# Streaming encoder trunk: rounds of key turning spread over the feed-forward, order of the value transfers, copy of the turned probabilities in two parts

## The diff under test

The eight rounds of key turning go to chunks 1, 3, 5, 7 and 9 of the first product (they were in chunks 1 to 8) and to units 1, 5 and 9 of the second. In both attention layers the small copy of new values is issued before the load of cached values, and the store of the values (1.5 MB) goes behind the loop of rounds. In layer 3 the copy to `pT_s` is made in two parts, columns 0 to 127 and 128 to 383; the product with the first block of values waits for the first part alone, and its result goes to another PSUM bank (4, except in the last round), since ScalarE still reads bank 6.

```diff
+TURN_UP = {1: 0, 3: 1, 5: 2, 7: 3, 9: 4}
+TURN_DOWN = {1: 5, 5: 6, 9: 7}
...
-            "new_zero": 1,
+            "new_zero": 1, "s_pT_ev": 4 * DB,
...
+        def out_bank(i, n):
+
+            return KT_BANKS if i == AHEAD and n < HEADS - 1 else SPT_BANK
...
                         act.wait_ge(*at(f["s_pT"], n))
-                        nc.scalar.activation(pT_s[:, (n - 1) % 2, :], ps[:, SPT_BANK, 0:T], ACT.Copy).then_inc(f["s_pT_ev"][0], 1)
+                        for lo, hi in ((0, P), (P, T)) if i == AHEAD else ((0, T),):
+                            nc.scalar.activation(pT_s[:, (n - 1) % 2, lo:hi], ps[:, SPT_BANK, lo:hi], ACT.Copy).then_inc(
+                                f["s_pT_ev"][0], 2 - (i == AHEAD))
...
                 for u in range(done, split_at):
                     w_lo_of(start + u + RING)
+                    if n == 2 * AHEAD - 1 and u in TURN_DOWN:
+                        turn_keys_ahead(TURN_DOWN[u])
...
-                    if i + 1 == AHEAD and 1 <= c <= DB:
-                        turn_keys_ahead(c - 1)
+                    if i + 1 == AHEAD and c in TURN_UP:
+                        turn_keys_ahead(TURN_UP[c])
...
-                        V.scalar_tensor_tensor(out=x_s[:, m % 2, :], in0=ps[:, SPT_BANK, T:T + P], scalar=rcp[:, m % 2, 2:3],
+                        V.scalar_tensor_tensor(out=x_s[:, m % 2, :], in0=ps[:, out_bank(i, m), T:T + P], scalar=rcp[:, m % 2, 2:3],
...
                 load_new(1)
-                store(1, f["stored"], fox_v_prompt, fox_v_sample)
                 for n in range(KV, 2 * DB + KV):
...
                     pool.wait_ge(*at(f["s_o"], n - KV + 1))
+                    if n - KV + 2 < 2 * DB:
+                        load_new(n - KV + 2)
                     if n < 2 * DB:
                         load_v(n)
-                    if n - KV + 2 < 2 * DB:
-                        load_new(n - KV + 2)
+                store(1, f["stored"], fox_v_prompt, fox_v_sample)
...
-                    pe.wait_ge(*at(f["s_pT_ev"], n + 1))
                     for a in range(3):
+                        if a < 2:
+                            pe.wait_ge(*at(f["s_pT_ev"], 2 * n + (1 + a if out_bank(i, n) != SPT_BANK else 2)))
                         for g in range(4):
...
-                            last = mm(ps[32 * g:32 * g + 32, SPT_BANK, T:T + P], pT_s[:, n % 2, a * P + 32 * g:a * P + 32 * g + 32], v,
+                            last = mm(ps[32 * g:32 * g + 32, out_bank(i, n), T:T + P], pT_s[:, n % 2, a * P + 32 * g:a * P + 32 * g + 32], v,
```

More of the change, by code:

```diff
@@ L296, in trunk_program @@
             "o": KD, "oT_hi": KD, "oT_lo": KD, **{f"{w}{n}": 16 * len(range(n, 2 * DB, m)) for w, m in (("k", KV), ("v", KV), ("n", 2)) for n in range(m)},
-            "new_zero": 1,
+            "new_zero": 1, "s_pT_ev": 4 * DB,
             **{k: 2 * DB for k in ("ktr", "kt_a", "kt_d", "s_scores", "s_nmax", "s_exp",
-                                   "s_pT", "s_pT_ev", "s_o", "s_x", "s_xT", "s_hi", "s_lo")},
+                                   "s_pT", "s_o", "s_x", "s_xT", "s_hi", "s_lo")},
             "kstored": 16 * 2,
```

## What the kernel has to compute

```python
def swiglu_ffn(x, w_in, w_out):
    a, u = jnp.split(x @ w_in, 2, axis=-1)
    return (jax.nn.silu(a) * u) @ w_out

def fox_sample(x, cache_k, cache_v, cache_lf, w_in, b_f, w_out):
    B, T, _ = x.shape
    P = cache_k.shape[1]                                    # 256 cached rows
    q, k, v, lf = fox_project(x, w_in, b_f)
    k_all = jnp.concatenate([cache_k.astype(k.dtype), k], axis=1)
    v_all = jnp.concatenate([cache_v.astype(v.dtype), v], axis=1)
    c = jnp.cumsum(jnp.concatenate([cache_lf.astype(jnp.float32), lf], axis=1), axis=1)
    kpos = jnp.arange(P + T)
    o = fox_attend(q, k_all, v_all, c[:, P:], c, kpos[P:], kpos)
    return o.reshape(B, T, D_MODEL) @ w_out, k, v, lf
```

## The kernel as it stood

| | before |
|---|---|
| time, median of 3 runs | 1880.71 us (1875.17 to 1886.13) |
| time of the profiled execution | 1884.85 us |
| its span | 1883.1 us |
| TensorE busy (PE) | 1839.5 us, 98% |
| VectorE busy (DVE) | 1001.6 us, 53% |
| ScalarE busy (ACT) | 710.6 us, 38% |
| GpSimd busy (POOL) | 245.9 us, 13% |
| DMA | 276.14 MB, mean 147 GB/s |

### Its profile

How to read it: one execution, slowest core, us unless ns; L and a number is a source line. 1 busy time by engine, 2 the same in 40 slices (tenths; PEclk the granted TensorE clock), 3 DMA queues, 4 the chain that set the end, 5 groups by cost and what they waited for, 6 DMA issues and landing times.

```text
span 1883.1 us, 28856 instructions
## 1 busy us (share of the span) xinstructions
PE 1839.5 (98%) x11876; PEld 1630.9 (87%) x11876; DVE 1001.6 (53%) x1601; ACT 710.6 (38%) x1128; POOL 245.9 (13%) x397
## 2 busy tenths in 40 slices
PE   8999999999999999999999999999999999999998
PEld 8777799998888887799998899998897667999986
DVE  4457653443567778744443665645364556544434
ACT  4246343333255454333332343323242353433321
POOL 3213070000011223230000101210021230000000
PEclk9999999999999999999999999999999999999999
DMA  6457254443353433444433447784354672443432
GB/s 225 149 194 231 81 162 130 123 131 127 107 164 111 129 108 103 119 140 133 124 126 130 148 123 208 232 239 149 123 168 138 223 247 92 138 131 123 128 130 78
DMA packets 190050, 276.14 MB, mean 147 GB/s; under 512 B 15357, under 2 KB 131181, under 8 KB 189920
## 3 DMA queue, kind: packets, MB, share of 16 engines
q1 hardware_dynamic: 169632, 205.57, 34.5%
q0 software_dynamic: 20288, 68.74, 11.6%
HBM read 251.58 MB, written 21.57 MB: 145 GB/s over the span
## 4 chain that ended last, share of the span: by engine, by line
PE 83%; DMA 6%; DVE 5%; ACT 3%; issue 2%; POOL 1%; SPq 0%; DVEq 0%; ACTq 0%
PE ps L1700 12%; PE ps L1701 12%; PE ps L1702 12%; PE ps L1712 11%; PE ps L1710 11%; PE ps L1711 11%; DMA k_nat<-in_cache_fox_k_dram 4%; DVE k_turn L968 2%; PE ps L2064 1%; PE ps L1733 1%; DMA kv_tok<-kv_tok 1%; POOL keys_t L1561 1%; PE ps L1928 1%; PE ps L2049 1%; DVE w_lo L824 1%
## 5 line engine op out<-in xcount | busy, mean ns | idle before, releaser
L824 DVE TENSOR_TENSOR w_lo<-w_raw,w_hi 128x1024 fp32r<-128x1024 f32 x370 | 450.0, 1229 | 645.6 <-ACT w_hi L473 645.0
L473 ACT ACTIVATE w_hi<-w_raw 128x1024 fp32r<-128x1024 f32 x370 | 389.0, 1059 | 792.0 <-DMA w_raw<-in_w_ffn_in_dram 361.3
L1700 PE MATMUL ps<-xT_hi,w_hi 128*128 128x384 f32 x1568 | 530.3, 338 | 6.0 <-DVE w_lo L824 4.5
L1701 PE MATMUL ps<-xT_lo,w_hi 128*128 128x384 f32 x1568 | 528.6, 337 | 0.0
L1702 PE MATMUL ps<-xT_hi,w_lo 128*128 128x384 f32 x1568 | 528.4, 337 | 0.0
L1700 PEld LDWEIGHTS ps<-xT_hi,w_hi 128*128 128x128 f32 x1568 | 296.0, 189 | 9.3 <-issue 5.0
L1701 PEld LDWEIGHTS ps<-xT_lo,w_hi 128*128 128x128 f32 x1568 | 296.1, 189 | 0.1
L1702 PEld LDWEIGHTS ps<-xT_hi,w_lo 128*128 128x128 f32 x1568 | 296.1, 189 | 0.0
L1712 PE MATMUL ps<-w_hi,hT_lo 128*128 128x512 f32 x528 | 210.6, 399 | 0.0
L1711 PE MATMUL ps<-w_lo,hT_hi 128*128 128x512 f32 x528 | 208.0, 394 | 0.0
L1710 PE MATMUL ps<-w_hi,hT_hi 128*128 128x512 f32 x528 | 207.5, 393 | 0.0
(11 more groups left out here) (337 smaller groups left out, 2029.1 us busy)
## 6 DMA issues: line engine op xcount, KB each, us to landing
w_raw<-in_w_ffn_in_dram SPq DMA_DIRECT2D x352, 256.0 KB, 3.2
w_raw<-in_w_ffn_out_dram SPq DMA_DIRECT2D x176, 256.0 KB, 2.9
w_raw<-in_w_fox_in_dram SPq DMA_DIRECT2D x96, 256.0 KB, 3.0
v_c<-in_cache_fox_v_dram POOLq DMA_DIRECT2D x32, 512.0 KB, 5.4
w_raw<-in_w_hgrn_in_dram SPq DMA_DIRECT2D x64, 256.0 KB, 3.1
k_c<-in_cache_fox_k_dram POOLq DMA_DIRECT2D x16, 512.0 KB, 5.0
w_raw<-in_w_fox_out_dram SPq DMA_DIRECT2D x32, 256.0 KB, 2.9
k_nat<-in_cache_fox_k_dram POOLq DMA_DIRECT2D x8, 1024.0 KB, 10.9
```

What stands on the lines that cost most here:

```text
L473: nc.scalar.activation(w_hi[:, slot, :], w_raw[:, slot, :], ACT.Copy).then_inc(hi_ready, 1)
L824: V.tensor_tensor(w_lo[:, slot, :], w_raw[:, slot, :], w_hi[:, slot, :].bitcast(F32), ALU.subtract).then_inc(lo_ready, 1)
L1700: mm(out, w_hi[:, slot, cols], x_hi[:, k, :], start=k == 0, stop=False, skip_group_check=True)
L1701: mm(out, w_hi[:, slot, cols], x_lo[:, k, :], start=False, stop=False, skip_group_check=True)
```

## On the chip

The edit hardly moved the run time (-0.42%).

The kernel after the change takes 1872.51 us (median of 10 runs, 1870.72 to 1875.11); the kernel before, in ten runs of its own, 1880.34 us (1875.17 to 1886.13). The ratio is 0.9958 with a 95% interval of 0.9944 to 0.9972: 7.8 us less, between 5.3 and 10.5. The runs also lie closer together, over 4.4 us where before they lay over 11.0 us.

What follows compares the result with a forecast made beforehand. The prediction took TensorE, busy 98% of the span, as the bound. Gains of 5.1 + 4.8 + 2.2 = 12.1 us, less about 1 us, took 1880.7 us to about 1870 us, range 1862 to 1878 us.

Steps and rivals of the forecast that it cites:

- Key turning: Layer 2, first feed-forward product: spreading the rounds removes 3.5 us of TensorE waits and 1.6 us of slower clock, 5.1 us.
- The rounds in the second product: Layer 2 feed-forward: the three rounds moved into the second product find VectorE lightly loaded; no separate size given.
- The strongest way to the other side: Three second-product rounds each wait 6.8 us, costing TensorE 20.4 us: 1894 us; slower by over 0.5% had chance 0.06.
- New values: Layer 3 attention: small copies come in time, removing 3.1 us of TensorE waits and 1.7 us of slower clock, 4.8 us.
- The copy in two parts: Layer 3 attention: a first part of 128 of 384 columns hides most of thirteen 0.2 us waits, about 2.2 us.
- The attention together: Layer 3 attention: 4.8 us from new values plus 2.2 us from the copy of turned probabilities, 7.0 us gained.
- Layer 0: Attention of layer 0: keeps the whole copy and shows no wait for values worth counting, so no gain.
- 1 us off for uncovered waits: Whole kernel: about 1 us deducted from the 12.1 us sum because a removed wait often uncovers another.
- The clock terms as a whole: Slower clock behind stalls would go: 1.6 us in layer 2's feed-forward, 1.7 us in layer 3's attention.

## Looking back

### Why the prediction was right, and where it was too high

The mechanism held, and the gain forecast was too large: 11 us, to 1870 us, where 7.8 us were measured, to a median of 1872.51 us, inside the range of 1862 to 1878 us. That is 0.42% less time, so the outcome lies in the class "within 0.5%", which had been given 0.39, and not in "faster by over 0.5%", which had been given 0.55. The main cause of the gain: TensorE, busy 98% of the span, no longer stands waiting for three things. In the profiled executions its waits for `w_lo`, the low halves of the weights, fell from 4.5 to 1.1 us over the whole span, those for the new values from 3.1 us to none, and those for the copied probabilities from 3.0 to 0.4 us: 9.1 us of waits. The main cause of the excess: 3.3 us of the forecast were two dips of the granted clock in the one profiled execution, which the change did not make rarer.

- **Key turning, forecast 5.1 us (3.5 us of waits and 1.6 us of a slower clock).** Mechanism right, size too large. The load of a round (10.9 us from issue to landing) is issued only behind the stores of the block before, and VectorE, which makes the low halves of the weights in the same stream, stood waiting for it in six of eight rounds, 40.9 us in all; with a round in every second chunk, and the last three in the second product, it waits once, 9.4 us. With the key turning alone spread, the median fell by 2.7 us (0.6 to 4.7). The stall varies from execution to execution: in the five profiles that have the rounds in consecutive chunks TensorE waited 3.5, 1.3, 2.6, 1.2 and 5.2 us for `w_lo`, 2.8 us in the mean. The stretch from the first key turning to the first bias product of the attention took 353.0 us before and 349.2, 350.5, 349.4 and 353.3 us in the other four, against 347.2 us after the change, so it was worth 3.9 us in the mean. Only one of the five, the one that the prediction was read from, shows a granted clock below 1.00 there.
- **The rounds in the second product would find VectorE free.** Right for TensorE, which shows no wait between 1100 and 1400 us but one of 0.2 us. The strongest way to the other side, in which each of the three rounds waits 6.8 us for its load and TensorE loses 20.4 us, came true in its first half for one round: the last one waited 9.4 us, 18.4 us after the start of the round before it. None of it reached TensorE. A unit of the second product lasts about 4.5 us (22 units from 1290 to 1390 us) and the ring holds six, which by this estimate is enough to cover 9.4 us; no run tests it.
- **New values, forecast 4.8 us (3.1 us of waits and 1.7 us of a slower clock).** The waits went to zero in the profiles of all four kernels that issue the small copies first. Of the two reasons given, the store out of the way and the load behind the copies, the second was enough: with the store of 1.5 MB left in its place and only the order of the two loads changed, the waits were gone all the same, and the copies landed in 2.3 us and not in 5.0. It was the 512 KB load ahead of a 32 KB copy in one queue. By the Trainium skill, "DMA: Bandwidth & Descriptors", the section on two DMAs through the same engine, descriptors of one queue start in order; the trace agrees, since the copy behind the load took about as long as the load, 5.0 against 5.8 us. The clock term again wasn't the rule: of three profiles with the old order (the kernel before, the copy in two parts alone, and that copy with the keys spread), with waits of 3.1, 1.8 and 3.6 us, only the first has a dip behind one of them. With the store left in its place and the order changed the median fell by 1.9 us (0.2 to 3.8), with the store moved as well by 1.1 us (-0.4 to 3.8), neither near 4.8 us.
- **The copy in two parts, forecast 2.2 us.** Right in the trace: thirteen waits of 0.2 us, 2.7 us in all, are gone, and TensorE shows no wait for the second instruction. By itself it lowered the median by 1.5 us, which is not clear of noise (-0.8 to 4.3). With both parts of the attention changed and the key turning as before, the stage is 53.1 us, as after the whole change, against 60.1 us before.
- **The attention together, forecast 7.0 us.** The stretch shrank by exactly 7.0 us in the profile, but with only the attention changed the median fell by 4.0 us (2.4 to 7.3). The same fault as with the keys: of the 7.0 us, 1.7 us were the clock dip of the one profiled execution.
- **Layer 0, forecast nothing.** Right: from the first to the last bias product it took 64.5 us before (128.0 to 192.5) and 64.6 us after (127.4 to 192.0).
- **1 us off for uncovered waits.** A small deduction where a larger one was due, for another reason. Of the 12.1 us, 3.3 us were clock terms read from one execution that took 1884.85 us, 4.1 us above the median of 1880.71 us that stood beside it. Without them the sum is 8.8 us, less the 1 us 7.8 us; that this is the measured figure to a tenth is luck, as no run shows the 1 us and the measured gain is uncertain by 2.6 us.
- **The clock terms as a whole, 3.3 us.** This is the part that was wrong. Each run has a mean granted clock: it is 0.999 in the profiles without a dip, 0.998 or 0.997 with one and 0.997 with two (the kernel before). Over 58 runs of the kernel before it is 0.9981 in the mean, over the 10 runs of the kernel after 0.9982. The difference is 0.1 us, and at most about 1 us with the scatter of the runs. Both kernels lose time to dips, and the change took away the waits but not the dips.

That the fault lies in these terms rests on this comparison and on the counts above, one profile in five and one in three, not on a kernel in which only the clock was changed. What each part is worth is known only roughly: the parts alone gave 2.7, 1.1 and 1.5 us, 5.3 us in sum, where the whole gave 7.8 us, and each of these figures is uncertain by about 2 us. Whether the parts help each other stays open.

### What to carry to other kernels

When the profile is of an execution slower than the median, terms read from it are too large, and those that need an accident (a dip of the clock behind a stall) first; compare the time and the mean granted clock of the profiled run with those of the other runs, or look at a second profile. On a queue that carries both, issue the small transfer that is needed next ahead of the large one that is needed later: here the large one landed no later after its issue for it, and TensorE never waited for it. Work that an engine on the supply path does between its other duties should be spaced at no less than the time of its own load, turn and store, here 10.9 us for the load, 4.3 us for the turn and 2.3 us for issuing the store, 17.5 us in all, against about 16 us of a chunk (44 units from 1110 to 1290 us in 11 chunks); the rounds of before that waited began 17.3 to 19.9 us apart. The place counts as well as the distance: where VectorE runs ahead of its other work, as at the last round after the change, it reaches the round before the load has landed, and here that cost nothing.

### What the runs showed of the hardware that was not expected

A stall of TensorE does not always bring the slower clock, and a short one can. Behind 2.2 us in one piece, before, the granted clock was 0.50 for 2 us; behind 2.9 us in one piece, in the kernel with only the attention changed, the stretches of 20 us around it show 1.00. Of the seven profiles, that of the key turning alone left out, five have dips, all at different places and each worth 1.6 to 1.8 us:

| kernel | dips, and the wait of TensorE that ended before each |
|---|---|
| before | 1240 us, 2.5 us for `w_lo`; 1506 us, 2.2 us for new values |
| value transfers alone | 59 us, 1.9 us for `z` |
| copy in two parts alone | 1492 us, 1.2 us for `p_s` |
| order of the loads alone | none |
| attention only | 755 us, 1.0 us for `vo` |
| all but the value transfers | 1093 us, 1.5 us for `xT_hi` |
| after | none |

Three of these dips in stretches of 20 us, of the value transfers alone, the attention only, and all but the value transfers:

```profile
60.00:80.00 20.00, 20.00 (x90) 15.66 (x88) 8.29 (x12) 6.24 (x7) 1.44 (x2) 0.93 0.37 118
740.00:760.00 20.00, 18.52 (x230) 14.43 (x229) 15.53 (x42) 6.49 (x17) 3.96 (x4) 0.91 0.27 84
1080.00:1100.00 20.00, 17.14 (x125) 16.22 (x124) 15.35 (x27) 9.96 (x18) 0.00 (x0) 0.91 0.18 54
```

The waits are not peculiar to the kernels that have the dip: before waited 2.1 us for `z` at the same place without one, and after waited the same 1.5 us for `xT_hi` and 1.2 us for `p_s` without one. By the Trainium skill, "TensorE: Matmul & The Clock Gate", Part 1, one kernel meets a different number of slow matmuls at its start from run to run. The runs here show the like in the middle of a kernel: profiles of the same code for a stage have the dip in some and not in others.

Two short copies from PSUM in a row cost ScalarE less than their sum. These are the copies to `pT_s` in layer 3, before (1500 to 1550 us) and after (1496 to 1540 us), in ns as least, median, most:

```profile
L642 ACT ACTIVATE pT_s<-ps x12: 490/490/490, 1499.9 to 1548.4; 128x384 f32<-128x384 f32 x12
```

```profile
L649 ACT ACTIVATE pT_s<-ps x22: 277/328/378, 1498.9 to 1537.6; 128x128 f32<-128x128 f32 x11, 128x256 f32<-128x256 f32 x11
```

By themselves they take 277 and 378 ns, but in the timeline of after the pair covers 0.55 us from start to end, against 0.49 us for the whole copy:

```profile
1503.05 0.55 ACT L649 ACTIVATE pT_s<-ps 128x128 f32<-128x128 f32 x2 [1.15 <-PE ps L2017]
...
1503.47 0.65 PE L2075 MATMUL ps<-v_c,pT_s 128*32 128x128 f32 x16
```

They overlap by about 0.1 us. TensorE starts 0.42 us after the first begins, straight behind its own earlier work.
